# A hybrid decoder step on eight cores: the SSD decays' logarithms spread by bf16 products of a three-part split

### Which function is being tuned?

```python
dt = jax.nn.softplus(dt_raw.astype(f32) + dt_bias.astype(f32))   # dt_raw: 8 columns of hn @ w_in
A = -jnp.exp(a_log.astype(f32))
...
la = dt * A
def step(h, inp):
    xc, dtc, lac, bc, cc = inp
    cum = jnp.cumsum(lac, axis=1)
    decay = jnp.exp(jnp.where(mask, cum[:, :, None] - cum[:, None, :], -jnp.inf))
    scores = jnp.einsum('bihn,bjhn->bijh', cc, bc) * decay
    xdt = xc * dtc[..., None]
    y = jnp.einsum('bijh,bjhp->bihp', scores, xdt) + jnp.einsum(
        'bihn,bhpn->bihp', cc * jnp.exp(cum)[..., None], h)
    c_last = cum[:, -1]
    h_new = jnp.exp(c_last)[:, :, None, None] * h + jnp.einsum(
        'bjhp,bjhn->bhpn', xdt * jnp.exp(c_last[:, None] - cum)[..., None], bc)
```

### What does the change do?

The projection of `dt`, its softplus, and the product with `A` move from the head of a super-chunk's x phase into the x phase of the super-chunk before it. `decay_log` writes the product three times, into columns 32 to 39, 64 to 71 and 96 to 103 of `larep`, which is zero elsewhere. `cumulate`, once for each super-chunk and one y phase earlier, makes the sums with the tokens along the free axis and the heads on partitions (two f32 products of 128 columns, two of 8 columns for `ccol`). `split3` on VectorE writes them as three bf16 parts (high, middle, low) into partitions 32 to 63, 64 to 95 and 96 to 127 of `cumS`: a rounding copy, a subtraction in PSUM, a second rounding copy, a second subtraction, each after the one before. `spread` replaces the eight f32 products of a chunk by eight bf16 ones: a 0/1 selector column, broadcast over 128 columns, times `cumS`. The two squares of ScalarE write their unused elementwise output into `og` and `yg` in place of a scratch tile `sqj`. In one ring the two `cum` entries of a super-chunk become one, placed in the y phase before.

```diff
-            def cumulate(c):
-                la_ = latok[:, c % 2, :]
-                b = take("cum", c)
-                e.wait_ge(*la.at(c // 2))
-                mm(b[:, 0:8], tri_f[:, :], la_, True, True).then_inc(*cum.up(c))
+            def cumulate(s):
+                b = take("cum", s)
+                e.wait_ge(*la.at(s))
+                for ci in range(2):
+                    mm(b[:, ci * 128:ci * 128 + 128], larep[:, ci, :], tri_f[:, :], True, True)
+                    i = mm(b[:, 256 + 8 * ci:264 + 8 * ci], tri_f[:, :], larep[:, ci, 32:40], True, True)
+                i.then_inc(*cum.up(s))
+
+            def spread(c):
...
+                e.wait_ge(*cs3.at(c // 2, "lo"))
                 for g in range(2):
                     b = v4(take("bcu%d" % g, c)[:, :], 4)
                     for hh in range(4):
-                        i = mm(b[:, hh, :], la_[:, 4 * g + hh:4 * g + hh + 1].broadcast_to([128, 128]), tri_f[:, :], True, True)
+                        i = mm(b[:, hh, :], selc[:, 4 * g + hh:4 * g + hh + 1].broadcast_to([128, 128]), cumS[:, c % 2 * 128:c % 2 * 128 + 128], True, True)
                     i.then_inc(*bcu.up(c, g))
# TensorE x_phase(p)
-                    bdt = take("dt", p)[:, 0:16].rearrange("p (t h) -> p t h", t=2)
-                    for ti in range(2):
-                        i = proj_tok(bdt[:, ti, :], 2 * p + ti, C_DT, 8)
-                    i.then_inc(*dtm.up(p))
+                if p == 0:
+                    dt_proj(0)
...
-                    cumulate(2 * p)
+                    if p == 0:
+                        cumulate(0)
+                    else:
+                        spread(2 * p)
                     for i in range(4):
                         b = take("kq", p, i)
                         proj(b[:, 0:SC], p, (C_K, C_Q)[i // 2] + (i % 2) * 128, 128).then_inc(*kqm.up(p, i))
+                    if p == 0:
+                        spread(0)
+                if p + 1 < NSC:
+                    dt_proj(p + 1)
                 if 2 <= p:
                     out_proj(p - 2, 1)
                 if p < NSC:
-                    cumulate(2 * p + 1)
+                    spread(2 * p + 1)
# TensorE y_phase(p), step i, after conv_proj
+                    if p + 1 < NSC and i == 2:
+                        cumulate(p + 1)
# ScalarE x_phase(p): exp and ln of dt leave the head (but for p = 0)
                 if 2 <= p:
                     final_square(p - 2, 0)
+                if p + 1 < NSC:
+                    dt_exp(p + 1)
+                    dt_ln(p + 1)
                 if p < NSC:
                     decays(2 * p + 1)
# ScalarE y_phase, squares (both alike)
+                            e.wait_ge(*ogt.at(c - 1))
-                            ins = act(sqj[:, h * 128:(h + 1) * 128], b[:, h * 128:(h + 1) * 128], AF.Square, accum_out=ss[:, 8 + h:9 + h])
+                            ins = act(og[:, h * 128:(h + 1) * 128], b[:, h * 128:(h + 1) * 128], AF.Square, accum_out=ss[:, 8 + h:9 + h])
# VectorE
+            def decay_log(s):
+                e.wait_ge(*dtx.at(s, "ln"))
+                if s:
+                    e.wait_ge(*cum.at(s - 1))
+                tt(larep[:, :, 32:128].rearrange("p t (a b) -> p t a b", a=3)[:, :, :, 0:8], dtts[:, s % 2, :, :].unsqueeze(2).broadcast_to([128, 2, 3, 8]),
+                   A_rep[:, :].unsqueeze(1).unsqueeze(1).broadcast_to([128, 2, 3, 8]), ALU.mult).then_inc(*la.up(s))
+
+            def split3(s):
+                b = bank_of[("cum", s)]
+                e.wait_ge(*cum.at(s))
+                ts(ccol[:, :, :], b[:, 256:272].rearrange("p (t h) -> p t h", t=2), -1.0, None, ALU.mult).then_inc(*ccd.up(s))
+                if s:
+                    e.wait_ge(*bcu.at(2 * s - 1, 1))
+                e.tensor_copy(out=cumS[:, :], in_=b[:, 0:SC]).then_inc(*cs3.up(s, "hi"))
+                e.wait_ge(*cs3.at(s, "hi"))
+                tt(b[64:128, 0:SC], b[64:128, 0:SC], cumS[64:128, :], ALU.subtract).then_inc(*cs3.up(s, "rest"))
+                e.wait_ge(*cs3.at(s, "rest"))
+                e.tensor_copy(out=cumS[64:128, :], in_=b[64:128, 0:SC]).then_inc(*cs3.up(s, "mid"))
+                e.wait_ge(*cs3.at(s, "mid"))
+                tt(cumS[96:128, :], b[96:128, 0:SC], cumS[96:128, :], ALU.subtract).then_inc(*cs3.up(s, "lo"))
+
             def differences(c):
-                e.wait_ge(*cum.at(c))
-                ts(ccol[:, :], bank_of[("cum", c)][:, 0:8], -1.0, None, ALU.mult).then_inc(*ccd.up(c))
-                e.wait_ge(*ccd.at(c))
+                e.wait_ge(*ccd.at(c // 2))
# VectorE y_phase(p), end of step i
                     sample(p, i)
+                    if i == 3 and p + 1 < NSC:
+                        split3(p + 1)
# VectorE, once at the start
+            for j in range(3):
+                pr = slice(32 + 32 * j, 64 + 32 * j)
+                e.tensor_copy(out=selc[pr, :], in_=ident_f[pr, 32 + 32 * j:40 + 32 * j]).then_inc(*k_sel.up(j))
```

More of the change, by code:

```diff
@@ L76, in ring_orders @@
         if p < NSC:
-            f += [("a", p), ("dt", p)]
+            f.append(("a", p))
+        if p == 0:
+            f.append(("dt", 0))
         if 1 <= p <= NSC:
@@ L92, in ring_orders @@
         if p < NSC:
-            c_ += [("cum", 2 * p), ("bcu0", 2 * p), ("bcu1", 2 * p)]
+            if p == 0:
+                c_.append(("cum", 0))
+            c_ += [("bcu0", 2 * p), ("bcu1", 2 * p)]
             f += [("kq", p, i) for i in range(4)]
+        if p + 1 < NSC:
+            f.append(("dt", p + 1))
         if 2 <= p:
@@ L97, in ring_orders @@
         if p < NSC:
-            c_ += [("cum", 2 * p + 1), ("bcu0", 2 * p + 1), ("bcu1", 2 * p + 1)]
+            c_ += [("bcu0", 2 * p + 1), ("bcu1", 2 * p + 1)]
         for i in range(8):
@@ L112, in ring_orders @@
                     c_ += [("y", c), ("h", c)]
+                    if i == 2 and p + 1 < NSC:
+                        c_.append(("cum", p + 1))
                 else:
@@ L171, in build_program @@
         negh = sb("negh", [128, 1], F32)
-        stg = sb("stg", [48, 128], F32)
         prm = sb("prm", [128, 48], F32)
@@ L205, in build_program @@
         Cpad = [sb("Cpad%d" % i, [128, 2, SC], BF16) for i in range(2)]
-        dtt = sb("dtt", [128, 2, 8], F32)
-        latok = sb("latok", [128, 2, 8], F32)
+        dtts = sb("dtts", [128, 2, 2, 8], F32)
+        larep = sb("larep", [128, 2, 128], F32)
+        cumS = sb("cumS", [128, SC], BF16)
+        selc = sb("selc", [128, 8], BF16)
         kpad = sb("kpad", [128, 4, 128], BF16)
@@ L214, in build_program @@
         ecum = [ecums[:, i, :, :] for i in range(2)]
-        ccol = sb("ccol", [128, 8], F32)
+        ccol = sb("ccol", [128, 2, 8], F32)
         decay = sb("decay", [128, 2, 8, 128], BF16)
@@ L224, in build_program @@
         yg = sb("yg", [128, 512], BF16)
-        sqj = sb("sqj", [128, 512], BF16)
         ogT = sb("ogT", [128, 2, 4, SC], BF16)
@@ L234, in build_program @@
         smp = sb("smp", [128, 676], F32)
+        stg = smp[0:48, 0:128]
         smpb = sb("smpb", [128, 320], BF16)
@@ L240, in build_program @@
         k_pool = sig("k_pool", keys=[(n,) for n in ("ones_f", "negh", "tri_f", "ident_f", "mask_bf", "ident_bf")])
-        k_zero = sig("k_zero", keys=[(n,) for n in ("S_f", "S_bf", "hT_f", "hpad", "xbc", "qpad", "C0", "C1", "kpad", "Bpad")])
+        k_zero = sig("k_zero", keys=[(n,) for n in ("S_f", "S_bf", "hT_f", "hpad", "xbc", "qpad", "C0", "C1", "kpad", "larep", "selc", "Bpad")])
         k_stg = sig("k_stg", keys=[(0,)], step=96)
@@ L245, in build_program @@
         k_prmT = sig("k_prmT", keys=[(0,)])
+        k_sel = sig("k_sel", range(3))
         k_prm = sig("k_prm", keys=[(n,) for n in ("prm", "nba2", "A")])
@@ L273, in build_program @@
         kqm = sig("kqm", SS, range(4)); kqd = sig("kqd", SS, range(4))
-        cum = sig("cum", CC); ccd = sig("ccd", CC)
+        cum = sig("cum", SS); ccd = sig("ccd", SS)
+        cs3 = sig("cs3", keys=[(s, n) for s in SS for n in ("hi", "rest", "mid", "lo")])
         bcu = sig("bcu", CC, two); dif = sig("dif", CC, two); dec = sig("dec", CC, two); ecu = sig("ecu", CC, two)
@@ L342, in build_program @@
             freed[("dt", s)] = dtr.at(s)
+            freed[("cum", s)] = cs3.at(s, "lo")
             for i in range(4):
@@ L354, in build_program @@
         for c in CC:
-            freed[("cum", c)] = ccd.at(c)
             freed[("bcu0", c)] = ecu.at(c, 0)
@@ L498, in out_proj, with dt_proj @@
                     i.then_inc(*otm.up(s, ti, half))
-            def cumulate(c):
-                la_ = latok[:, c % 2, :]
-                b = take("cum", c)
-                e.wait_ge(*la.at(c // 2))
-                mm(b[:, 0:8], tri_f[:, :], la_, True, True).then_inc(*cum.up(c))
+            def dt_proj(s):
+                b = take("dt", s)[:, 0:16].rearrange("p (t h) -> p t h", t=2)
+                if s:
+                    e.wait_ge(*xnTr.at(2 * s + 1))
+                for ti in range(2):
```

(70 more changed lines are left out.)

### What does the profiler show before the change?

How to read it: one execution, slowest core, us unless ns; L and a number is a source line. 1 busy time by engine, 2 the same in 40 slices (tenths; PEclk the granted TensorE clock), 3 DMA queues, 4 the chain that set the end, 5 groups by cost and what they waited for, 6 DMA issues and landing times.

```text
span 644.6 us, 14239 instructions; the slowest of 8 cores (638.8 to 644.6 us)
## 1 busy us (share of the span) xinstructions
PE 548.2 (85%) x4375; PEld 393.3 (61%) x4375; DVE 451.1 (70%) x997; ACT 348.1 (54%) x814; POOL 170.6 (26%) x268
## 2 busy tenths in 40 slices
PE   2629986998699878998799979997999988998994
PEld 1427545776377655677478757776577756673661
DVE  5157764779688987699569976898679957663333
ACT  4466667654746556555745673657565565342221
POOL 7012112532203231042203540335014221231322
PEclk9969995999699998999799989999899989998998
DMA  9999999401204002221213121411120201020401
GB/s 160 175 146 173 158 154 172 106 29 39 85 17 151 24 29 82 96 76 36 67 64 104 49 55 42 152 38 61 35 100 18 83 1 67 2 79 9 132 2 69
DMA packets 30506, 50.50 MB, mean 78 GB/s; under 512 B 5946, under 2 KB 17821, under 8 KB 30432
## 3 DMA queue, kind: packets, MB, share of 16 engines
q0 software_dynamic: 15664, 14.21, 17.4%
q1 hardware_dynamic: 14768, 35.38, 17.3%
HBM read 50.63 MB, written 13.26 MB: 99 GB/s over the span
## 4 chain that ended last, share of the span: by engine, by line
PE 52%; issue 13%; DVE 12%; ACT 10%; DMA 7%; POOL 3%; DVEq 1%; ACTq 0%; POOLq 0%; SPq 0%
PE pb L456 49%; DMA glas<-xn 4%; DMA w_in_bf<-w_in 3%; DVE caccs L1121 3%; DVE yx L1113 2%; DVE yx L1118 1%; DVE og L1121 1%; ACT sqj L797 1%; ACT L797 1%; DVE tg L1121 1%; PE pt L479 1%; POOL mrgT L1565 1%; ACT tg L797 1%; PE pt L610 1%; ACT decay L797 1%
## 5 line engine op out<-in xcount | busy, mean ns | idle before, releaser
L456 PE MATMUL pb<-xnT,w_in_bf 128*128 128x256 bf16 (+1 forms) x1728 | 211.1, 278 | 13.4 <-DMA w_in_bf<-w_in 8.1
L456 PEld LDWEIGHTS pb<-xnT,w_in_bf 128*128 128x128 bf16 (+1 forms) x1728 | 169.7, 99 | 47.7 <-issue 18.4
L456 PE MATMUL pb<-w_in_bf,xnT 128*128 128x512 bf16 (+1 forms) x512 | 96.8, 330 | 9.0 <-ACT tg L797 8.5
L1565 POOL TENSOR_TENSOR mrgT<-tg 128x256 bf16<-128x256 f32 x64 | 49.9, 780 | 137.5 <-DVE tg L1121 137.5
L1121 DVE SCALAR_TENSOR_TENSOR caccs<-xbc_raw,prm,caccs 128x256 f32<-128x256 f32 x144 | 67.9, 534 | 16.3 <-ACT caccs L797 16.1
L456 PE MATMUL pb<-wout,mrgT 128*128 128x512 bf16 x256 | 68.1, 427 | 1.9 <-POOL mrgT L1565 1.8
L456 PEld LDWEIGHTS pb<-w_in_bf,xnT 128*128 128x128 bf16 x512 | 40.3, 98 | 47.1 <-issue 13.4
L797 ACT ACTIVATE tg<-pb 128x512 f32<-128x512 f32 x64 | 38.1, 595 | 55.6 <-PE pb L456 43.3
L1121 DVE SCALAR_TENSOR_TENSOR tg<-tg,pb 128x512 f32<-128x512 f32 x64 | 43.7, 683 | 33.4 <-PE pb L456 27.4
L456 PEld LDWEIGHTS pb<-wout,mrgT 128*128 128x128 bf16 x256 | 26.8, 108 | 39.5 <-issue 18.7
L456 PE MATMUL pb<-ogT,wbrg 128*128 128x256 bf16 x256 | 38.4, 272 | 11.8 <-ACT tg L797 7.3
(11 more groups left out here) (226 smaller groups left out, 1001.7 us busy)
## 6 DMA issues: line engine op xcount, KB each, us to landing
xb<-xp SPq DMA_DIRECT2D x32, 512.0 KB, 5.0
w_in_bf<-w_in POOLq DMA_DIRECT2D x8, 1024.0 KB, 51.6
yp<-xb SPq DMA_DIRECT2D x16, 512.0 KB, 3.0
wout<-w_out POOLq DMA_DIRECT2D x2, 1024.0 KB, 66.1
w_in_bf<-w_in POOLq DMA_DIRECT2D x3, 512.0 KB, 26.8
ebn<-sgla SPq DMA_DIRECT2D x5, 256.0 KB
glas<-ebn SPq DMA_DIRECT2D x5, 256.0 KB
ebn<-sssm SPq DMA_DIRECT2D x5, 256.0 KB
```

The source lines that it names most:

```text
L456: return e.matmul(out, lhsT=lhsT, rhs=rhs, start=start, stop=stop)
L1565: e.tensor_tensor(out=mrgT[:, i, :], in0=tg[:, 0, :], in1=tg[:, 1, :], op=ALU.add).then_inc(*mrg.up(p - 1, i))
```

### How long did it take before?

| | before |
|---|---|
| median of 3 runs | 644.27 us (643.25 to 645.4) |
| the profiled execution's own time | 646.16 us |
| its span, slowest of 8 cores | 644.6 us |
| TensorE matmul busy (PE) | 548.2 us, 85% |
| VectorE busy (DVE) | 451.1 us, 70% |
| ScalarE busy (ACT) | 348.1 us, 54% |
| GpSimd busy (POOL) | 170.6 us, 26% |
| chain of work that ended last | PE 52%, issue 13%, DVE 12%, ACT 10%, DMA 7% |

### What was expected?

TensorE was taken to set most of the pace, close to VectorE where the change acts. From 644.3 us, 14 us gained in the x phases and 9 us lost to the split gave 639.3 us; predicted 639.5 us, range 631 to 647.

### What happened to the run time?

Run time went up by 2.6%.

The changed kernel takes 661.72 us against 644.38 us: the ratio is 1.0255, 95% interval 1.0231 to 1.0279. It is slower by 16 us, where 5 us faster was forecast, and the time lies outside the range. The median of the changed kernel is over four runs; one of them (701.3 us, with a lower clock on one die) is left out of the ratio.

What follows compares the result with a forecast made beforehand.

Steps and rivals of the forecast that it cites:

- the first term: x phases: 2.0 us saved in each of seven steady super-chunks, 14 us gained in all.
- eight bf16 products replace 2.03 us by 0.61 us: TensorE, x phase: 1.4 us less in each of 16 chunks, about 23 us of work, little of it shortening the phase.
- the wait for VectorE's ktT: x phase, after the first spread: TensorE already waits 0.33 us for ktT, and a quicker spread lengthens that wait.
- the second spread: x phase: VectorE's 0.35 us wait for TensorE there goes.
- the split costs 1.2 us on average, 9 us in all: VectorE, y phase between steps 3 and 4: about 1.8 us at full length, 1.2 us on average, 9 us lost over seven.
- a discount for super-chunks where VectorE has slack: y phase: the split's 1.8 us lies on the path in super-chunks with sample work, less elsewhere; 1.2 us on average.
- The strongest way to the other side: VectorE bounds every y phase: full 1.8 us split plus 0.9 us sums (19 us), x phases give 14 us: 649 us.

### Why was the prediction wrong?

**Main cause of the slowdown.** The three-part split runs on VectorE at the end of step 3, directly ahead of the operations (xdt, yx, scm, ATm) that TensorE's next products wait for; ATm are the masked scores. It takes 2.3 us there. Put alone into the kernel of before, a load of the same shape and dependence (1.84 us long) took it from 645.4 to 660.4 us, 2.4% slower (interval 2.1% to 2.8%), against 2.55% for the whole change. Cut to one copy in the changed kernel, the time fell from 661.7 to 648.6 us; moved whole to the end of step 7, where VectorE otherwise waits for TensorE, it fell to 649.7 us. TensorE's waits for ATm were 7.0 us in all before, 17.9 us with the change, 19.4 us with the load alone and 7.2 us with the split moved. They grew in six of the eight super-chunks.

**Two terms of the forecast failed.** Its sum was 644.3 - 14 + 9 = 639.3 us: 14 us gained in the x phases, 9 us lost to the split. With the split cut to one copy or moved, the changed kernel still takes 4 to 5 us more than the one before, where the first term alone would put it 14 us below. So some 18 us of the 22 us by which the forecast missed are the gain that didn't come, with the new sums in it. The split, priced 3 to 6 us too low, is the rest.

**That eight bf16 products replace 2.03 us by 0.61 us** was right: they take 0.61 us. The new f32 sums cost some 0.9 us as said, and TensorE's busy time fell by 12.3 us where 15 us were forecast. In time, though, the forecast put the sums at nothing. Making them bf16 brought 2.4 us, not clear of noise.

**That the x phases give back 14 us** was the first term to fail. By marks on TensorE (from the projection of a to the first transposes of the y phase) they shortened by 9.9 us, but the four steps behind them lengthened by 13.8 us. There TensorE now waits for ScalarE's exponentials of the sums (ecums, 5.3 us in all) at the first bank that it needs back; the new sums stand there too. That the wait for VectorE's ktT would grow the forecast had said (0.3 us before, 12.3 us after). But it closed its account at the end of the x phase and did not ask who frees the banks behind it. With the spread alone put back to f32, TensorE had 21.8 us more to do, the x phases lasted 14.8 us longer and the four steps behind them 10.6 us less, and the kernel took 663.9 us, a rise in the ratio of 0.0026 that is within the intervals. So the 22 us of TensorE work that the bf16 spread saves are worth about 2 us, and by the intervals not more than 5.

Inside this term, the forecast's rows price only 1.24 of the 2.0 us per super-chunk (0.35 for ccol, 0.35 for the second spread, 0.54 for the dt projection). The 0.54 us gave nothing. The projection is still in the x phase, 0.55 us long and further back. At the head, from the projection of a to the transposes of yg, it is 3.37 us before and 3.42 us after in super-chunk 3, since these transposes wait for ScalarE's ogT in any case.

**That the split costs 1.2 us on average, 9 us in all,** was the second. It measured 15.0 us as a load alone and 12 to 13 us inside the changed kernel. Its length was 2.3 us and not 1.8: the forecast's own upper prices (four operations of 0.41, three gaps of 0.17, ccol 0.15) add up to 2.3 us, and the partial operations cost as much as the whole one (0.43 to 0.44 us on 32 or 64 partitions, 0.41 us on 128), each waiting for the one before.

The forecast took a discount for super-chunks where VectorE has slack, and the waits bear some of it out. TensorE's waits for ATm grew by 10.9 us over seven splits, 1.6 us each: nothing in super-chunk 0, 1.3 to 1.8 us in 4 to 6, 1.9 to 2.4 us in 1 to 3. Where the cost shows is another matter. In 1 and 2, with the full sample work, a later wait for ScalarE shrank (3.14 and 2.66 us before, 0.33 and 0.35 us after) and steps 4 to 7 took 0.1 and 0.5 us more. In 3 to 6 they took 1.6 to 4.1 us more.

And a part came on top that the sum didn't hold, the clock. In super-chunk 3 the wait of 4.03 us was followed by eight products of 3.62 in place of 1.89 us, and the granted clock from step 4 to the next super-chunk was 0.88 (1.00 before). With products on constants put into that wait it stayed at 1.00 and the stretch was 2.1 us shorter. The Trainium skill, in TensorE: Matmul & The Clock Gate, section HAM oscillation — how this bites in real kernels, describes products that start cold again after a wait in which TensorE idles (there for a DMA); this row agrees. The wait's length alone doesn't settle it in these traces: with the load alone a wait of 3.60 us at the same place was followed by 1.89 us, and in the last super-chunk of the changed kernel a wait of 2.06 us by 3.58 us.

**The strongest way to the other side** (the split at its full length in every super-chunk, with the new sums on top, 649 us) had the mechanism of the loss. It counted the sums at 6 us, where 2.4 us is what making them bf16 brought, and it kept the 14 us of gain, and so came out 13 us too low.

What stays open: with the split cut or moved the kernel is still 0.8 to 0.9% above the one before. The copy that is left, the sums, the new place of the dt projection and the squares' new waits are candidates; they were not separated. With the f32 spread put back the x phases still last 4.9 us longer than in the kernel before, and no run says why. The effects do not add up either: the split is worth 12 to 13 us inside the changed kernel and its load alone 15 us in the one before.

### What carries over to other kernels?

Work taken off the busiest engine is worth only what the next engine's waits leave of it: follow the gain past the end of the stage, to the next bank or buffer that another engine must free. Here 22 us less work brought about 2 us.

Work put on a helper engine is paid for if it stands ahead of something that the busiest engine already waits for, even a little: seven loads of 1.84 us cost 15 us. The same work at a place where the helper idled took back 12 of the 17 us.

A wait on the row is the sign to look for, but neither the wait nor its absence is the price. In super-chunks 4 to 6 there was none before, and 1.3 to 1.8 us after. In super-chunks 1 and 2 it grew by 1.9 and 2.1 us, and a later wait shrank by more. Read the length of the whole stage as well.

### What did the runs show of the hardware?

- At 256 columns VectorE's time for these operations did not fall with the partitions: from PSUM 0.41 us on 128 partitions (a copy), 0.43 us on 64 (a copy), 0.44 us on 64 and 0.43 us on 32 (subtractions); from SBUF 0.28 us on 128 and 0.29 us on 64 (copies). Splitting a part off by partitions saved nothing here.
- The same f32 to bf16 copy of 128x256 took 0.41 us from PSUM and 0.28 us from SBUF. The Trainium skill, in VectorE: DVE Perf Modes, section Why PSUM operands drop a tier, says that an f32 operand in PSUM leaves only the base rate; the two rows agree with it.
- Extra products on constants, put into a wait of TensorE, kept the granted clock at 1.00 where it had been 0.88, and the stretch with the extra work was 2.1 us shorter (26.1 against 28.2 us). In two other super-chunks the clock rose from 0.94 to 1.00 and the stretch gained only 0.3 us each.
- Waits of much the same length were followed by either clock level: the eight products behind took 1.89 us after a wait of 3.60 us in one kernel and 3.06 to 3.62 us after 3.52 to 4.03 us in another; after 2.06 us of waiting they took 3.58 us in the changed kernel and 1.89 us in the one with the f32 spread.
